# Query and token turns moved into the tiles of the next projection unit, ahead of attention

**Profile.** One profiled execution on the slowest core, in us unless ns is written; L12 is line 12 of the kernel. 1 busy time (PEld: TensorE's weight loads), 2 busy tenths in 40 slices (PEclk: granted clock), 3 DMA queues, 4 the chain that ended last, 5 costly groups with the idle time before them and its releaser, 6 DMA issues.

```text
span 1931.4 us, 33161 instructions
## 1 busy us (share of the span) xinstructions
PE 1883.2 (98%) x13269; PEld 1797.8 (93%) x13269; DVE 1311.8 (68%) x2135; ACT 861.1 (45%) x1465; POOL 99.8 (5%) x93
## 2 busy tenths in 40 slices
PE   7999999999998999999999999899999999999999
PEld 4998899999988999999999999866699999999999
DVE  5555956666777688788888877766546853663663
ACT  4645742222435366234335445555535541441551
POOL 0000000000010000000000026411100000000000
PEclk9999999999999999999999999999999999999999
DMA  8221013444322233433443333100023222222222
GB/s 314 88 69 44 18 61 132 137 146 150 98 82 71 83 109 120 142 114 112 143 132 117 101 102 99 39 12 1 1 62 102 87 76 68 74 68 85 76 68 74
DMA packets 57386, 177.53 MB, mean 92 GB/s; under 512 B 7616, under 2 KB 9536, under 8 KB 57152
## 3 DMA queue, kind: packets, MB, share of 16 engines
q1 hardware_dynamic: 55152, 172.17, 27.2%
q10 hardware_dynamic: 2128, 3.93, 0.8%
HBM read 170.05 MB, written 4.46 MB: 90 GB/s over the span
## 4 chain that ended last, share of the span: by engine, by line
PE 86%; DVE 8%; ACT 3%; issue 2%; DMA 1%; SPq 0%; DVEq 0%; ACTq 0%
PE ps L392 75%; PE ps L2277 2%; PE ps L2262 2%; PE ps L982 1%; DVE w_lo L378 1%; DVE PT L2395 1%; DVE x L997 1%; PE ps L2225 1%; PE ps L2224 1%; ACT w_hi L370 1%; DMA modw<-in_w_modA 1%; ACT yv L1873 0%; PE ps L1421 0%; PE ps L2285 0%; DVE Sr L1901 0%
## 5 line engine op out<-in xcount | busy, mean ns | idle before, releaser
L370 ACT ACTIVATE w_hi<-raw 128x1024 fp32r<-128x1024 f32 (+1 forms) x221 | 230.4, 1043 | 590.8 <-PE ps L392 590.5
L378 DVE TENSOR_TENSOR w_lo<-raw,w_hi 128x1024 fp32r<-128x1024 f32 (+1 forms) x221 | 275.6, 1247 | 301.5 <-ACT w_hi L370 300.7
L392 PE MATMUL ps<-h_hi,w_hi 128*128 128x320 f32 x1392 | 322.3, 313 | 8.6 <-DVE w_lo L378 3.1
L392 PE MATMUL ps<-h_lo,w_hi 128*128 128x320 f32 x1392 | 318.2, 310 | 2.8 <-DVE h_lo L785 1.6
L392 PE MATMUL ps<-h_hi,w_lo 128*128 128x320 f32 x1392 | 317.5, 309 | 0.0
L392 PEld LDWEIGHTS ps<-h_hi,w_hi 128*128 128x128 f32 x1392 | 231.3, 188 | 14.9 <-DVE w_lo L378 5.0
L392 PEld LDWEIGHTS ps<-h_lo,w_hi 128*128 128x128 f32 x1392 | 233.0, 188 | 4.1 <-DVE h_lo L785 2.5
L392 PEld LDWEIGHTS ps<-h_hi,w_lo 128*128 128x128 f32 x1392 | 233.0, 188 | 0.0
L392 PE MATMUL ps<-ya_hi,w_hi 128*128 128x320 f32 (+1 forms) x896 | 207.4, 313 | 0.0
L392 PE MATMUL ps<-ya_hi,w_lo 128*128 128x320 f32 (+1 forms) x896 | 204.9, 310 | 0.0
L392 PE MATMUL ps<-ya_lo,w_hi 128*128 128x320 f32 x896 | 203.8, 309 | 0.0
(11 more groups left out here) (311 smaller groups left out, 2975.4 us busy)
## 6 DMA issues: line engine op xcount, KB each, us to landing
raw<-in_ffn_up SPq DMA_DIRECT2D x88, 512.0 KB, 3.5
raw<-in_hyb_in SPq DMA_DIRECT2D x49, 512.0 KB, 4.0
mrawB<-in_w_modB SPq DMA_DIRECT2D x48, 512.0 KB, 4.4
mrawA<-in_w_modB SPq DMA_DIRECT2D x64, 256.0 KB, 2.7
raw<-in_ffn_down SPq DMA_DIRECT2D x32, 448.0 KB, 3.3
raw<-in_hyb_out SPq DMA_DIRECT2D x16, 512.0 KB, 4.1
raw<-in_ffn_down SPq DMA_DIRECT2D x16, 512.0 KB, 3.5
modw<-in_w_modA SPq DMA_DIRECT2D x12, 512.0 KB, 12.7
```

What stands on the lines that cost most here:

```text
L370: act.activation(w_hi[:, i % 2, 0:n], raw[:, b % RAW, 0:n], ACT.Copy).then_inc(S("w_hi"), 1)
L378: eng.tensor_tensor(w_lo[:, i % 2, 0:n], raw[:, b % RAW, 0:n], w_hi[:, i % 2, 0:n].bitcast(F32), SUB).then_inc(S("w_lo"), 1)
L392: last = pe.matmul(pj(f, c1 - c0)[:, hh, :], w[:, i % 2, k * 128:(k + 1) * 128], v[:, k, c0:c1], start=(k == 0 and n == 0), stop=(k == s.K ...
```

**Timings so far.**

- median of 3 runs: 1933.05 us (1932.51 to 1933.94)
- the profiled execution: 1933.16 us, of which the span is 1931.4 us
- mean granted TensorE clock: 0.995 of 2.4 GHz
- TensorE busy: 1883.2 us, 98% of the span
- VectorE busy: 1311.8 us, 68%
- ScalarE busy: 861.1 us, 45%
- GpSimd busy: 99.8 us, 5%

**Computes.**

```python
q, k, v = jnp.split(h @ w_qkv, [ATT_HEADS * ATT_HD, (ATT_HEADS + ATT_KV_HEADS) * ATT_HD], axis=-1)
q = rms_norm(q.reshape(b, L, ATT_HEADS, ATT_HD)) * q_gain
k = rms_norm(k.reshape(b, L, ATT_KV_HEADS, ATT_HD)) * k_gain
...
q = apply_rope(q, rope[0], rope[1])
keys = jnp.concatenate([kv_ctx[0], apply_rope(k, rope[0], rope[1])], axis=1)
...
return blocked_attention(q, keys, vals) @ w_o, k, v
```

**Modification.** The function `pe_unit_flip` becomes `pe_unit_between`, which takes a table: tile number to what is issued ahead of that tile. In unit i token turn i-1 stands ahead of tile 5 and query turn i-2 ahead of tile 6. Unit 2 has token turn 1 alone; unit 3 has query turn 0 ahead of tile 1, token turn 2 ahead of tile 5 and query turn 1 ahead of tile 7; unit 11 has the first scores ahead of tile 4, token turn 10 ahead of tile 5 and query turn 9 ahead of tile 6. ScalarE's and VectorE's lists follow: squares, root, sum and scaling of item i now stand in round i, where they stood in round i-1 of the next. The load of the exponential's table (the `warm` line) moves from round 10, after query turn 8, to round 9, ahead of it. The splits of unit 12 (the first of the output projection) move behind query turn 9. The three pieces of query turn 9 leave the attention loop. The number of instructions does not change. GpSimd's list does not change.

```diff
-        def pe_unit_flip(pe, s, r, n, more=None):
+        def pe_unit_between(pe, s, r, between):
...
             for k in range(KT):
-                if k == KT // 2:
-                    pe_flip(pe, n)
-                    if more:
-                        more()
+                if k in between:
+                    between[k]()
                 last = pe_tile(pe, s, r, k, b, f, XS["norm10"])
...
             for i, (name, r) in enumerate(QKV):
+                between = {5: lambda: pe_turn(pe, i - 1), 6: lambda: pe_flip(pe, i - 2)}
                 if i == 2:
-                    pe_unit(pe, stages[name], r, 0, XS["norm10"])
-                elif i > 2:
-                    pe_unit_flip(pe, stages[name], r, i - 3, (lambda: pe_att_first(pe)) if i == 11 else None)
-                if 2 <= i < 11:
-                    pe_turn(pe, i - 1)
+                    del between[6]
+                elif i == 3:
+                    between = {1: lambda: pe_flip(pe, 0), 5: lambda: pe_turn(pe, 2), 7: lambda: pe_flip(pe, 1)}
+                elif i == 11:
+                    between[4] = lambda: pe_att_first(pe)
+                if i >= 2:
+                    pe_unit_between(pe, stages[name], r, between)
...
# act_qkv, round i, after act_split and the wait for token turn i-2
-                if i == 10:
-                    squares(9)
                 if i == 11:
                     act_put0(act)
                 act_shifted(act, s, r, 0, sT3[:, i % 2, :], (0, 128))
                 if 3 <= i < 5:
                     act_double(act, i - 3)
+                    act.wait_ge(S("roped"), i - 2)
+                    act.dma_start(o["k"][:, (i - 3) * 128:(i - 2) * 128], kout[:, i - 3, :]).then_inc(S("st_k"), 16)
+                if i == 1:
+                    squares(0)
+                    roots(0)
+                if i == 2:
+                    act_flip(act, 0)
                 if 1 <= i < 10:
-                    squares(i - 1)
-                if 1 <= i < 11:
-                    roots(i - 1)
+                    squares(i)
+                    roots(i)
+                if i == 9:
+                    act.activation(warm[:, :], eps, ACT.Exp)
+                if i == 10:
+                    act_probs(act, 0)
+                if 2 <= i < 11:
+                    act_flip(act, i - 1)
                 if i == 10:
                     act_split(act, s.u0 + r + 2)
...
# dve_qkv, round i, after dve_product and low_split
                 if i == 1:
                     dve_mod(dve, "modE", MA // 4 + 4)
+                    chain(0)
+                if i == 2:
+                    dve_flip(dve, 0)
+                if i == 10:
+                    dve_top(dve, 0)
                 if 1 <= i < 11:
-                    chain(i - 1)
+                    chain(i)
+                if 2 <= i < 11:
+                    dve_flip(dve, i - 1)
                 if i == 10:
                     low_split(dve, s.u0 + r + 2)
-                if i >= 2:
-                    for n in flips_of(i - 2):
-                        if n < 9:
-                            dve_flip(dve, n)
-                if i == 10:
-                    chain(10)
-                    dve_top(dve, 0)
...
# pe_att_first
-            pe_turn(pe, 10)
             pe.wait_ge(S("k_double"), 64)
             pe_scores(pe, 0)
...
# pe_att, act_att, dve_att
-                if n == 1:
-                    pe_flip(pe, 9)
...
-                    if n == 1:
-                        act_flip(act, 9)
...
-                    if n == 1:
-                        dve_flip(dve, 9)
```

More of the change, by code:

```diff
@@ L2083, in act_double @@
                 act.dma_start(t[64:128, 2 * n:2 * n + 2, :, :].bitcast(F32), t[0:64, 2 * n:2 * n + 2, :, :].bitcast(F32)).then_inc(S("k_double"), 16)
-        def flips_of(i):
-            return [CHAIN.index(i)] if i in CHAIN else []
         def pe_turn(pe, i):
@@ L2130, in act_qkv @@
                     act_double(act, i - 3)
-                if 1 <= i < 10:
-                    squares(i - 1)
-                if 1 <= i < 11:
-                    roots(i - 1)
+                    act.wait_ge(S("roped"), i - 2)
[5 more added lines that the diff above has]
+                    act_flip(act, 0)
+                if 1 <= i < 10:
+                    squares(i)
[6 more added lines that the diff above has]
+                    act_flip(act, i - 1)
                 if i == 10:
                     act_split(act, s.u0 + r + 2)
-                if 2 <= i < 4:
-                    act.wait_ge(S("roped"), i - 1)
-                    act.dma_start(o["k"][:, (i - 2) * 128:(i - 1) * 128], kout[:, i - 2, :]).then_inc(S("st_k"), 16)
-                if i >= 2:
-                    for n in flips_of(i - 2):
-                        if n < 9:
-                            act_flip(act, n)
-                if i == 10:
-                    act.activation(warm[:, :], eps, ACT.Exp)
-                    act_probs(act, 0)
         def dve_qkv(dve):
```

**Estimate beforehand.** TensorE was taken as the bound, busy throughout units 3 to 10, so new waits there count. Waits and query turn 9 add 5.5 us, less 1.2 (attention) and 0.35 (clock): +3.95 on 1933.16 gives 1937.1, range 1934.4 to 1939.4.

**Outcome.** About level: a run takes 0.25% more time than it did.

The change makes the kernel slower: 1938.43 us (median of 8 runs, 1936.35 to 1940.96) against 1933.49 (8 runs, 1932.21 to 1935.18). The ratio is 1.0025, with a 95% interval of 1.0016 to 1.0034, which is 4.8 us, between 3.1 and 6.6. The prediction was 1937.1 and its range 1934.4 to 1939.4. The profiled execution is the fastest of the eight: 1936.35 us, span 1934.6 (before: 1933.16 and 1931.4).

A forecast was written before the change was run, and what follows sets the result against it.

The forecast's parts named there:

- Token turn 1: Ahead of tile 5 of unit 2: waits for L2160 of item 0 to finish reading the PSUM tile; cost 0.33 us.
- Query turn 0: Ahead of tile 1 of unit 3: waits for GpSimd's last add of item 0; cost 1.45 us.
- Query turn 1: Ahead of tile 7 of unit 3: L378 comes inside GpSimd's run and delays it; cost 1.1 us, bounds 0 and 1.3.
- Token turn 3: Late by some 0.2 us, since query turn 1's late parts hold back the product of unit 3.
- Units 4 to 10: Steady units: L378 meets GpSimd mid-run, a wait of 0.3 us about every second unit; cost 0.9, bounds 0 and 2.1.
- Table load: Exponential's table ahead of query turn 8 on ScalarE makes unit 10's product late for the first scores; cost 1.0 us.
- Start of attention: With query turn 9 gone, scores 6 start 11.2 us after unit 11, not 12.4; gain 1.2 us.
- The clock: Falls right behind the idle piece ahead of scores 1, costing some 1.3 us against 1.65 before; gain 0.35 us.
- rival B: At the start of attention the clock doesn't fall: +2.65 us, 1935.8 us in all; chance 17%.
- A: In the projection GpSimd loses nothing to L378, so the 1.1 and 0.9 drop out: +1.95, 1935.1 us; chance 17%.
- C: Pause at unit 11's end doesn't come, as VectorE gets the product early: -2.8, 1930.3 us, faster than before; chance 8%.
- D: GpSimd bounds the stage, meeting L378 twice a unit; each unit and query turn 0 pay more: 1939.2 us; chance 13%.

The follow-up runs named there:

- query turns late: Against the changed kernel, token turn 1 and query turns 0 and 1 stand at later tiles, in units 2 to 4; 1939.22 us, ratio 1.0027.
- turns spaced: Against the changed kernel, 13 tiles from token turn to query turn, not 9; key's DMAs late, table load moved, query turn 9 after scores 1; 1931.07 us, ratio 0.9986.
- store late: Against the changed kernel, ScalarE issues the two key stores behind the squares and root of the round, not ahead; 1937.43 us, ratio 1.0015.
- table back: Against the changed kernel, the load of the exponential's table goes back behind query turn 8's high part on ScalarE; 1937.51 us, ratio 1.0021.
- split kept out: Against the changed kernel, VectorE in rounds 3 to 9 waits for GpSimd to finish the item before issuing split L378; 1938.89 us, ratio 1.0024.
- the three undone: Against the changed kernel, query turn 9 back in attention, key's DMA late and table load late, all together; 1936.52 us, ratio 1.0017.
- query turn 9 back: Against the changed kernel, query turn 9 alone goes back into the attention loop behind item 1; 1939.60 us, ratio 1.0027.
- product first: Against the changed kernel, VectorE does the product of unit 11 ahead of query turn 9's low part and unit 12's split; 1937.76 us, ratio 1.0017.
- three fastest kernels: Changed kernel with turns spaced, 1931.07 us; kernel before with query turn 9 early, 1930.35; that plus earlier table load and first maximum, 1930.15.

**Why the prediction was right, and where it was not.**

The sign, the size and the main places were right: 4.8 us slower for 3.95 forecast. By its own steps:

- **Token turn 1**: forecast 0.33, measured 0.37. **Query turn 0**: 1.45 and 1.33; the add took 1.54 us, as forecast from VectorE's being away. **Query turn 1**: 1.1 and 1.0, with L378 inside GpSimd's run, both stretched. **Token turn 3**: 0.2 and 0.4. But the run with the query turns late showed these four to be one cost, some 3.1 us: GpSimd's first three items at full latency, which query turn 2 pays if the earlier turns don't. It goes away only when query turn 2 moves too (turns spaced).
- **Units 4 to 10**: forecast 0.9, measured 50.65 - 49.00 = 1.65. The part that was argued, the meeting of L378 and GpSimd, is at most the 0.5 that the late store leaves, so it was forecast too dear. Nor was every second query turn late by 0.3, as forecast: query turns 5 to 8 each come 8.23 to 8.26 us behind the one before, for 8.17 in the kernel before. The step that failed is "ScalarE has over 1 us free ahead of each token turn, hence the key's DMA issues hide". The two issues cost 1.15 us (store late). The prediction gave an issue no time of its own; the trace before has 0.47 to 0.62 us for the key's two issues (L2083), and no third in a row. On the meeting, the Trainium skill (SBUF — State Buffer, Who interferes with whom) has the shared read port held for a whole instruction; the rows agree that both sides pay in mid-run (L378 2.02 us for 1.24, the add L2019 2.42 for 1.55).
- **Table load**: 1.0 and 0.9 (table back).
- **End of unit 11**: 4.98 of waits and 0.55 forecast, 5.7 and 0.55 measured, +6.2.
- **Start of attention**: forecast a gain of 1.2 at scores 6, measured 6.23 - 5.29 = 0.94. The wait for the product was as forecast (3.04 us), but the reason given for the gain was wrong: the pause spent all that the removal of the query turn opens. With the query turn put back, E to scores 6 takes the same 11.5 us. What was won is the 0.92 us that the first transpose waited for the exponential of item 0 before; that row wasn't read. Scores 6 came 11.49 us behind unit 11, and later than 11.2 was one of the prediction's own signs of being wrong.
- **The clock**: forecast a fall that costs 1.3, thus a gain of 0.35 on before. In the profiles of after and of its repeat it didn't fall, so the profiled pair won 5.3 - 4.0 = 1.3 there, near to rival B's 1.65. In four other kernels it fell behind the same pause and cost 0.7 to 1.6 by scores 8, where 1.3 was forecast. That after's other runs are slower than its profiled one, by 2.1 us in the median, and at a lower mean clock, fits a fall in some of them, here or at other places; which, their traces would have to tell, and there are none.

The rivals: A (GpSimd loses nothing) is out, since L2013 and L378 are both stretched, though the 0.5 of the steady part lies about halfway to it. C (the pause doesn't come) is out. D (GpSimd the bound) holds for the first three items and not after.

So the sum came near partly by luck. At scores 6 it was 5.5 - 1.2 = 4.3 and is 5.3: 1.15 left out for the DMA issues, 0.3 too much gained in attention, 0.4 too much for the meeting. The profiled pair won that microsecond back by the clock (4.0 at scores 8); the medians, 4.9 us apart, did not.

**What to carry to other kernels.**

When a step that depends on a chain through four engines is issued earlier, write its distance beside the chain's length with what is queued ahead at each engine, DMA issues too: 9.6 us against 9.05 left 0.55, less than one stretched add (0.86) or one held DMA issue (1.26) takes, and four more tiles of distance gave back all but 0.35 us of the waits. A pause at a start isn't removed by moving one instruction ahead of the others (3.04 us became 0.44 and 2.07); look for the place where both engines wait already, as query turn 9 found between scores 1 and token turn 11 (-0.17% by itself). And a wait put in to avoid contention must be checked for the loop that it closes.

**What the runs showed of the hardware.**

- A DMA issue on ScalarE's queue took 0.35 us alone, 0.47 to 0.54 and 0.61 to 0.62 as first and second of a row, and 1.26 as third, both times (after).
- Of L378 and GpSimd's last add, the one that starts second pays most. Before, the add starts first: add 1.58 us, L378 2.21 (at 1168.72 and 1169.17; alone 1.57 and 1.24). With the turns moved, L378 starts first: L378 1.68, add 2.42 (at 1183.02 and 1183.70).
- The granted clock doesn't follow the length of a wait alone: 3.04 us ahead of scores 1 with the clock at 1.00 (after and its repeat) and with a fall to 0.50 (table back, query turns later, key's DMA late, split kept out); 1.91 us with a fall (before, the three undone) and without (query turn 9 back); 2.07 us with a fall (product first); 1.97 us amid full units with a fall, and 8.34 us for a stretch that takes 7.19 in after. In the three fastest kernels, where no wait from the first transpose to scores 8 is above 0.92 us, it did not fall there.
- The eight runs of the changed kernel differ by up to 4.6 us, and mostly in step with the mean granted clock, while the turns of this stage repeat within 0.04 us. A cost of 1 us could be read in the timeline of one execution, and not in one median against another.
